# A two-part model on one core: norm sums in other places, score tiles added on VectorE, last roundings on ScalarE

## The edit

- *First norm.* ScalarE squares each tile into its own buffer (`x_squares`, the first into `ps_t`). VectorE adds the eight after its last `h_lo`, and PE does one product after block 8; the turning of the root comes after block 10 instead of 13. ScalarE, no longer VectorE, makes `eps_tok`, behind that root, and waits there for `rms_tok`.
- *Memory's norm.* It moves from the attention into the lead of `a_in`. ScalarE squares the memory's tiles in four instructions of 512 columns ahead of x's root; VectorE adds them in three and makes a second reciprocal, kept in `rstd_mem`. PE does two products of 256 columns after the seventh lead step (k = 6). The eight lead steps of the memory's products then follow `MEM_INPUT` turn by turn, and their remaining products are spread over 37 turns instead of 38.
- *Constants.* `rot` and `pair_ones` leave the constants.
- *First head.* PE makes 10 products of constants ahead of `head_scores` part 0 and 5 ahead of part 1 (`idle_products`); their result is not used.
- *Score tiles.* VectorE adds `hg_s_f` and `hg_s_b` into `hg_ke_f` behind the states, and that instruction raises `hg_chain`. PE's `head_out` multiplies the values by the sum, one product for each block of tokens instead of two.
- *Last outputs.* ScalarE rounds six finished heads (`heads_hi`), and VectorE makes only their rests (`heads_rest`), between parts of the last head. The split of tile 3 moves ahead of part 3 in head 6. In the last head PE's lead of `b_out` takes tiles in other groups, `out_lead(9)` stands ahead of the last updates, and `head_sum(6)` follows `out_lead(4)`.
- *ScalarE's order in heads 1 to 6.* The second `head_rest` comes behind `head_square` and the copy of `hg_v`.

```diff
@@ tables
-        MEM_SUMS = MEM_INPUT + DT // 2 + 1
-        MEM_LEAD = [MEM_INPUT + 1 + k for k in range(4)] + [MEM_SUMS, MEM_SUMS, MEM_SUMS + 1, MEM_SUMS + 2]
-        MEM_FIRST, MEM_UNITS = MEM_LEAD[-1] + 2, 38
+        MEM_LEAD = [MEM_INPUT + 1 + k for k in range(DT)]
+        MEM_FIRST, MEM_UNITS = MEM_LEAD[-1] + 2, 37
@@ PE
-                for i in {3: [0, 1], 7: [2, 3, 4], 11: [5, 6, 7]}.get(at, []):
...
-                    sum_square(i, DT, const("ones"))
-                if at == 13:
+                if at == 8:
+                    pe.wait_ge(small_in, 16)
+                    summed_norm()
+                if at == 10:
...
+            def both_norms(k):
+                early_norm(k)
+                if k == 6:
...
+                    take_t(rms_ready, n["rms"])
+                    pe.wait_ge(x_total, n["x"])
+                    for half in range(2):
+                        mm = nc.tensor.matmul(ps_t[:, 0:MEM], const("ones"), mem_sq[:, 0, half * MEM:(half + 1) * MEM],
+                                              start=(half == 0), stop=(half == 1))
+                    mm.then_inc(x_summed, 1)
...
-            also[MEM_SUMS].append(mem_sums)
...
-                    out_lead(2 * j)
-                    out_lead(2 * j + 1)
+                    for k in [(0, 1), (2, 3), (4, 5), (6, 7, 8), ()][j]:
+                        out_lead(k)
+                        if k == 4:
+                            head_sum(HG_HEADS - 2)
...
-                    parts = [(hg_v[:, b, :], hg_s_f[:, b, :]), (hg_v[:, b, :], hg_s_b[:, b, :])]
+                    parts = [(hg_v[:, b, :], hg_ke_f[:, b, :])]
...
+            def idle_products(count):
+                out_free()
+                for _ in range(count):
+                    nc.tensor.matmul(ps_o[:, 0:P], const("ones"), const("ident"), start=True, stop=True)
...
                     head_in(1, 3)
+                    idle_products(10)
                 head_scores(h, 0)
...
                     head_in(1, 4)
+                    idle_products(5)
                 head_scores(h, 1)
...
+            out_lead(9)
             head_updates(HG_HEADS - 1, 0)
@@ ScalarE
-                    squared(x_res[:, i, :])
-            root(DT, 1.0 / D, small["eps_d"][:])
+                    x_square(i, x_squares[:, i, :] if i else ps_t[:])
+            x_root()
+            act.wait_ge(rms_tok_made, 1)
+            nc.scalar.activation(small["eps_tok"][:], small["rms_tok"][:], ACT.Square, scale=(HEAD_DIM * EPS) ** 0.5).then_inc(eps_made, 1)
...
+            act.wait_ge(mem_loaded, 16)
+            for i in range(DT // 2):
+                nc.scalar.activation(mem_sq[:, i, :], mem[:, 2 * i:2 * i + 2, :].rearrange("p a n -> p (a n)"), ACT.Square).then_inc(x_sq, 2)
             x_root()
+            n["x"] += DT
+            root(n["x"] // DT, 1.0 / D, small["eps_d"][:], MEM, summed=x_summed)
...
+            def heads_hi(first, end):
...
+                    act.wait_ge(hg_normed, i + 1)
+                    nc.scalar.activation(o_hi3[:, X_HEADS + i, 0:T], o2[:, X_HEADS + i, :], ACT.Copy).then_inc(o_hi_made, 1)
...
                 round_slot(h, 1)
+                if h == HG_HEADS - 1:
+                    heads_hi(0, 2)
                 head_rest(h, 0)
                 round_slot(h, 2)
-                if h < HG_HEADS - 1:
+                if h == 0:
                     head_rest(h, 1)
+                elif h == HG_HEADS - 1:
+                    heads_hi(2, 5)
                 if h:
                     head_square(h - 1)
...
+                if 0 < h < HG_HEADS - 1:
+                    head_rest(h, 1)
                 if h:
                     head_root()
                 if h == HG_HEADS - 1:
                     head_rest(h, 1)
+                    heads_hi(5, 6)
@@ VectorE
+            x_sums()
...
+            for i in range(1, DT // 2):
+                dve.wait_ge(x_sq, n["x"] + 2 * i + 2)
...
+                step(nc.vector.tensor_tensor(mem_sq[:, 0, :], mem_sq[:, 0, :], mem_sq[:, i, :], ALU.add), x_total if i == DT // 2 - 1 else None)
+            n["x"] += DT
             invert_rms(rstd_in)
+            invert_rms(small["rstd_mem"], cols=MEM)
...
+            def heads_rest(first, end):
+                for i in range(first, end):
+                    dve.wait_ge(o_hi_made, i + 1)
...
+                    step(nc.vector.tensor_tensor(o_lo2[:, X_HEADS + i, :], o2[:, X_HEADS + i, :], f32(o_hi3[:, X_HEADS + i, 0:T]),
+                                                 ALU.subtract), o_ready)
...
+                step.wait()
+                step(nc.vector.tensor_tensor(hg_ke_f[:], hg_s_f[:], hg_s_b[:], ALU.add), hg_chain)
...
                 head_in(h + 1, 0)
+                if h == HG_HEADS - 1:
+                    heads_rest(0, 2)
                 head_queries(h, 0)
                 head_levels(h, 0)
+                if h == HG_HEADS - 1:
+                    heads_rest(2, 5)
...
+                if h == HG_HEADS - 2:
+                    split_out(X_HEADS - 1, o_hi3, x_o)
+                elif h == HG_HEADS - 1:
+                    heads_rest(5, 6)
                 head_in(h + 1, 3)
                 head_scores(h, 1)
                 head_in(h + 1, 4)
+                if h == HG_HEADS - 1:
+                    split_out(X_HEADS + h - 1, o_hi3)
                 head_scores(h, 2)
-                if 1 <= h < X_HEADS or h == HG_HEADS - 2:
-                    split_out(min(h, X_HEADS) - 1, o_hi3, x_o)
+                if 1 <= h < X_HEADS:
+                    split_out(h - 1, o_hi3, x_o)
```

## The computation

```python
def rms_norm(x, g):
    return x * rsqrt(mean(x * x, -1) + EPS) * g

# first part: one block
h = rms_norm(x, norm1_g)
q, k, v, bg, cg, xc = split(h @ w_in)        # attention of 16 heads (q, k normed per head),
x += merge(attn(q, k, v), conv(bg, cg, xc), h @ w_gate) @ w_out   # and a gated convolution
x += square(relu(rms_norm(x, norm2_g) @ w_up)) @ w_down

# second part: two layers, both also attend to a memory of 256 vectors
mem_n = rms_norm(mem, mem_norm_g)
for layer in range(2):
    u = rms_norm(x, norm_g[layer, 0])
    mem_kv = mem_n @ w_mem_kv[layer]
    y = mixer[layer](u, mem_kv)   # 0: windowed attention with sinks; 1: gated linear attention
    x += rms_norm(y, norm_g[layer, 1])
    f = conv_ffn(rms_norm(x, norm_g[layer, 2]))
    x += rms_norm(f, norm_g[layer, 3])
```

## The kernel as it stood

| | before |
|---|---|
| median of 3 runs | 2479.86 us (2478.64 to 2480.70) |
| the profiled execution | 2478.52 us |
| its span | 2476.6 us |
| PE busy | 2397.0 us |
| PEld busy | 1972.3 us |
| POOL busy | 1470.2 us |
| DVE busy | 1218.1 us |
| ACT busy | 649.3 us |
| moved by DMA | 214.63 MB |

### Profiler output for the unedited kernel

How to read it: one execution, slowest core, us unless ns; L and a number is a source line. 1 busy time by engine, 2 the same in 40 slices (tenths; PEclk the granted TensorE clock), 3 DMA queues, 4 the chain that set the end, 5 groups by cost and what they waited for, 6 DMA issues and landing times.

```text
span 2476.6 us, 32800 instructions
## 1 busy us (share of the span) xinstructions
PE 2397.0 (97%) x12202; PEld 1972.3 (80%) x12202; DVE 1218.1 (49%) x1996; ACT 649.3 (26%) x1314; POOL 1470.2 (59%) x1475
## 2 busy tenths in 40 slices
PE   8999999999999999889999999999999989999997
PEld 6877778887888888777788888888788777888885
DVE  3325654334302325766348552055787874765402
ACT  3223321002201113545221110025666532111100
POOL 7654546667666667544458777661333544877761
PEclk9999999999999999999999999999999999999998
DMA  4222222222232322211122222221122112232221
GB/s 159 92 97 88 81 77 100 96 94 94 94 100 96 119 94 94 77 63 59 62 84 94 102 94 95 101 78 67 60 67 70 59 53 68 94 103 94 95 101 51
DMA packets 59762, 214.63 MB, mean 87 GB/s; under 512 B 6624, under 2 KB 6752, under 8 KB 59488
## 3 DMA queue, kind: packets, MB, share of 16 engines
q1 hardware_dynamic: 56880, 206.68, 24.6%
q10 hardware_dynamic: 2736, 5.96, 0.7%
HBM read 210.51 MB, written 2.10 MB: 86 GB/s over the span
## 4 chain that ended last, share of the span: by engine, by line
PE 85%; DVE 10%; ACT 3%; issue 1%; DMA 0%; POOL 0%; DVEq 0%; ACTq 0%; POOLq 0%
PE acc L554 23%; PE acc L556 23%; PE acc L555 23%; PE ps_s L697 2%; PE ps_o L725 2%; PE ps_t L711 2%; PE acc L766 1%; PE acc L768 1%; PE acc L767 1%; DVE hg_in L2062 1%; DVE hg_in L1609 1%; DVE hg_level_q L2110 1%; DVE hg_level_k L2110 1%; DVE hg_qd_both L2093 1%; DVE ps_s L1565 1%
## 5 line engine op out<-in xcount | busy, mean ns | idle before, releaser
L511 POOL CAST w_hi<-w_raw 128x512 fp32r<-128x512 f32 x702 | 453.8, 675 | 766.4 <-DMA w_raw<-stream 766.2
L554 PE MATMUL acc<-h_hi,w_hi 128*128 128x512 f32 (+1 forms) x1844 | 723.7, 392 | 6.6 <-DVE h_lo L1531 2.9
L556 PE MATMUL acc<-h_hi,w_lo 128*128 128x512 f32 (+1 forms) x1844 | 706.8, 383 | 0.0
L555 PE MATMUL acc<-h_lo,w_hi 128*128 128x512 f32 (+1 forms) x1844 | 705.5, 383 | 0.0
L513 POOL TENSOR_TENSOR w_lo<-w_raw,w_hi 128x512 fp32r<-128x512 f32 x384 | 511.6, 1332 | 192.6 <-ACT w_hi L1452 192.5
L515 POOL TENSOR_TENSOR w_lo<-w_raw,w_hi 128x512 fp32r<-128x512 f32 x384 | 535.2, 1394 | 0.0
L554 PEld LDWEIGHTS acc<-h_hi,w_hi 128*128 128x128 f32 x1844 | 348.5, 189 | 74.2 <-DVE h_lo L1531 4.6
L556 PEld LDWEIGHTS acc<-h_hi,w_lo 128*128 128x128 f32 x1844 | 347.5, 188 | 69.4
L555 PEld LDWEIGHTS acc<-h_lo,w_hi 128*128 128x128 f32 x1844 | 348.4, 189 | 64.2 <-issue 0.5
L1587 DVE COPY y_all<-acc 128x512 f32<-128x512 f32 x31 | 21.4, 692 | 271.5 <-PE acc L556 240.0
L554 PE MATMUL acc<-hid_hi,w_hi 128*128 128x512 f32 x352 | 138.9, 395 | 0.0
(11 more groups left out here) (344 smaller groups left out, 3702.0 us busy)
## 6 DMA issues: line engine op xcount, KB each, us to landing
w_raw<-stream SPq DMA_DIRECT2D x384, 512.0 KB, 3.2
toeplitz<-ext_in ACTq DMA_DIRECT2D x16, 256.0 KB, 3.9
out<-x_res SPq DMA_DIRECT2D x4, 512.0 KB, 2.6
x_res<-x_in SPq DMA_DIRECT2D x3, 512.0 KB, 6.9
mem<-mem_in ACTq DMA_DIRECT2D x1, 1024.0 KB, 7.1
consts<-consts_in SPq DMA_DIRECT2D x1, 784.0 KB, 9.7
x_res<-x_in SPq DMA_DIRECT2D x2, 256.0 KB, 4.9
rope<-rope_in ACTq DMA_DIRECT2D x1, 512.0 KB, 8.0
```

The source lines that it names most:

```text
L511: nc.gpsimd.tensor_copy(hi[:, half], raw[:, half]).then_inc(hi_made, 1)
L554: nc.tensor.matmul(ps, hi, x_hi[:, k, 0:cols], start=(k == 0), stop=False)
L555: nc.tensor.matmul(ps, hi, x_lo[:, k, 0:cols], start=False, stop=False)
L556: mm = nc.tensor.matmul(ps, lo, x_hi[:, k, 0:cols], start=False, stop=(k == st.kt - 1))
```

## A guess before measuring

PE was busy 97% of the span, but a VectorE-ScalarE ring was taken to pace the heads. First norm -7.2, memory's norm -10.9, heads -3.3: -21.4 us from 2478.5 to 2457.1, as median 2458.5 us, range 2450 to 2467.

## Measured

The edit saved 0.92% of the run time.

The changed kernel takes 2456.95 us (median of 4, 2454.79 to 2458.11) against 2479.25 us for the kernel before: a ratio of 0.9908, 95% interval 0.9891 to 0.9926. The forecast was 2458.5 us, with a range of 2450 to 2467. The profiled execution took 2454.79 us (span 2453.0).

The account below looks back on a forecast made before the run.

Parts of the forecast that it names:

- casts: Last head: six casts leave VectorE for ScalarE, 0.49 us each and a gap, -3.1 us.
- The memory's terms: Memory's norm: wait 8.9, half-clock loss 2.9 and sum 0.4 go; products +0.9 and uncovered turn +0.5 come; -10.9 us.
- no half clock there: Sign that the forecast is right: no wait and no half-speed clock at the memory's sum.
- A ring of VectorE and ScalarE: Heads: VectorE, ScalarE, VectorE wait on each other, not on PE, and set the 38.78 us from scan to scan.
- the sign I named for PE's pace: Heads: a period at or under 38.8 us would show that PE paces them; that rival had chance 0.16.
- Step (b): Heads: adding the score tiles on VectorE costs 0.72 us in each of seven heads, +5.0; eighth head -0.2.
- The first rival: Heads: the score-tile add waits for GpSimd every time, 1.64 instead of 0.69 us, +6.7 in all; chance 0.15.
- Step (f): Heads: ScalarE takes `hg_v` before the second `head_rest`; PE's 6.2 us wait goes, but VectorE's keys come next: 0.
- Step (c): Head 6: splitting tile 3 ahead of part 3 adds a cast, a subtraction and gaps to VectorE's path, +1.2 us.
- Step (e): Last two heads: VectorE's 6.9 us wait for score tiles goes; `out_lead(9)` before the updates costs +0.7 us.

Follow-up runs that it names:

- GpSimd held back: Changed kernel with the first seven slots of `b_out` rounded by ScalarE instead of GpSimd: 2451.4 us.
- the locks taken out: Changed kernel with eight slots of `b_out` rounded by ScalarE, the last three late, and tile 3 split after head 6's last score tile: 2442.1 us.

## Looking back

### Why the prediction came out right, point by point

- *The total:* 2456.95 against 2458.5, and this nearness is in part luck. The norms carry most of the gain and were right; in the heads an error of 3 us ahead of the last head's scan (+2.3 instead of +5.5) and one of 3 us behind it (-5.5 instead of -8.8) cancelled.
- *First norm, memory's norm, idle products, casts:* right in place and size (-7.2 against -6.5 to -7.1; -10.9 against -10.0 to -11.2, by undoing it 12 to 13; 0; -3.1 against 3.1 to 3.2, this one by a single trace). The memory's terms add up to -10.8, not -10.9, and its seen size contains a loss that was not forecast: the half clock near 1033 us, at most half of its 3.4 to 6.8 us (an estimate). By the sign "no half clock there" the forecast held at the sum, but not at the wait for the memory's `h_lo` ahead of it.
- *What bounds the heads:* right. A ring of VectorE and ScalarE sets the period; PE sets it only where the ring falls under 38.59. But the sign I named for PE's pace, a period of 38.8 us or less, did appear, and the ring was the cause all the same. Only leaving the add out told the two apart. In the kernel before the two lay close together: the same products of PE ran in 38.59 us a head with the add undone, so PE had some 0.19 us to spare in a head of 38.78, too little to appear in its list of waits. PE's waits at `head_out` came to 2.9 us over six heads, not to 1.5 in each.
- *Step (b), the add:* mis-sized, 0.43 instead of 0.72 us a head. "GpSimd's work there is fixed, so its waits are shared rather than added" was the right reason, but I did not take its consequence off the price: the product two places behind the add gives back 0.36. The first rival (1.64 a head) fell with it.
- *Step (f), ScalarE's order, forecast at 0:* missed. It shortens the ring by 0.47 us, by moving the rounding of a slot that stands behind it in ScalarE's queue, and with it GpSimd's subtractions. 38.78 + 0.43 - 0.47 = 38.74, against 38.75 seen: the period stood still because two edits cancelled. In head 6 the edit exchanged one wait of 4.8 us for another, from `hg_v` to the logarithm.
- *Step (c), the split of tile 3:* mis-sized, 2.36 instead of 1.2 us; I priced it free of GpSimd, in the head where GpSimd is busiest. With GpSimd held back, head 6 was 1.26 longer than the heads before it.
- *Step (e), the end of the heads:* the forecast for the last head was 8.8 us and 5.5 came. The wait for `o_lo` went, but PE then waited for keys (2.5) and score tiles (3.5). The first goes when GpSimd is held back, so there VectorE was held up by GpSimd. The second stays (3.28), so it comes from VectorE's own order: I set four copies (3.0 us) against PE's products and left out the seven other instructions between the first copy and the second; from copy to copy it is 5.55 us with GpSimd idle. The 44.51 us of the earlier trace rows pointed there, with GpSimd busy for 28.42 of them, and I read it as a lag and did not ask for its cause.
- *Not forecast:* 1.7 us between the memory's stage and the heads. A stretch of 3.4 us at half clock is there in some executions (the kernel before, the memory's norm back, the add left out, the locks taken out: 579.5 to 580.1 us) and not in the others (577.8 to 578.6); the runs don't tie it to an edit, so these 1.7 us of the gain are luck too.

The Trainium skill's rule (SBUF — State Buffer, Who interferes with whom) was weighed as a rival at the add alone; stretched instructions like those that it speaks of were also behind steps (c), (f) and the keys of (e). It also says that a VectorE instruction with at most one SBUF input, outside certain faster modes, does not contend; the rows agree where an accumulator is one input: `scaled`, with `acc` (not in SBUF but in PSUM) as one input, took its 0.69 us at 1872.25 while GpSimd's subtractions of the fourth slot ran, in the rows of the changed kernel's head 4 above.

### What to carry to other kernels

Where two engines hold each other up, as VectorE and GpSimd did here, an instruction's price is not its duration: ask which stretched instruction stands behind it and how much of that goes, and treat whatever starts the other engine's work (here ScalarE's rounding) as part of the path. A period that does not change is no proof that an edit was free; undo the parts one by one. When one engine runs ahead with work that nobody needs yet, tie it to an event of the engine that it holds up.

### What the hardware showed that I had not expected

- Beside GpSimd even the smallest instructions of VectorE stretch: a product of 4 columns took 1.14 us beside a subtraction and 0.17 without one.
- GpSimd's instructions stretch too: subtractions of 1.29 us took up to 1.77 beside VectorE's instructions.
- GpSimd's roundings hold VectorE up less than its subtractions: a product of 0.42 us took 0.72 beside the one and 1.39 beside the other.
